# A hybrid gMLP and Mamba-2 encoder step: two RMSNorm scalings moved to ScalarE, the causal convolution split anew between GpSimd and VectorE

## The chip, the cores and the metric

The program runs on all 8 cores of one Trainium2 chip. Each core takes one of the 8 prompt streams (4,096 rows) and 4 of the 32 sample streams (64 rows each); the cores exchange nothing. The metric is the device time of one execution in microseconds, that of the slowest core. Five engines of a core are spoken of: TensorE (PE in the profile, PEld its weight load), VectorE (DVE), ScalarE (ACT), GpSimd (POOL) and SyncE (SP), which issues the transfers.

## The reference, cut to what matters

```
h = rms_norm(x, norm_in_w) @ w_in          # columns: u | v | g_a | z | xBC | dt
a_out = u * (W_s LN(v) + b) * silu(g_a)    # gMLP branch, 8 groups of 128 channels
xBC   = silu(causal depthwise conv, width 4, over 1536 channels, + bias)
y     = ssd_scan(xs, dt, A, B, C) + xs * D # Mamba-2 branch, 16 heads, carried state
b_out = rms_norm(y * silu(z), norm_w)
out   = rms_norm(x + concat(a_out, b_out) @ w_out, norm_f_w)
```

The outputs are the rows of both kinds of stream, the last states of the scan and of the convolution, and the normalised v of the samples.

## The kernel before, in words

A core works through 36 tiles: 32 of 128 rows (its prompt stream) and 4 of 64 rows (its samples). Before them it loads `w_in` and `w_out` from memory in pieces of 128x512, through four staging tiles (`cvA`, `cvB`, `Ft`, `hT`), and ScalarE and VectorE turn the pieces into bf16.

A tile has two halves. `phase1` normalises the input rows `XF` into `H1x`, transposes them into `xT` and multiplies by `w_in` in 12 column groups (three x, d, two each of z, g, u, v). The groups use the two halves of the PSUM tile `P_IP` in turn, so a group starts only when the half is empty again. The three x groups are copied to `xbc_bf`, transposed by TensorE, and copied into `raw` (12 blocks of 128 channels, channels on the partitions). Then the convolution (`mk_conv`) makes `actT` from `raw`: blocks 0 to 3 on GpSimd in 8 instructions (L635 to L642) with `cvA` and `cvB` as its accumulator and product, blocks 4 to 11 on VectorE, each one tensor_scalar (L651) and three scalar_tensor_tensor (L655) into one of four `cvD` pieces; a Silu on ScalarE ends each. The last two groups (v) stay in both halves of `P_IP` until their LayerNorm statistics are known; ScalarE then writes them, scaled, to `cvA` and `cvB` (L601), GpSimd multiplies and adds the LayerNorm weights there (L604, L608), and only that empties `P_IP` for the next tile.

`phase2` of a tile runs the scan and the output. `d_acum` makes the decay terms: transposes to `P_S`, a chain of small VectorE instructions (L739 to L744), the tile `Rfl` (L747 and L750), and a small matmul L753. `d_gmlp` is L710 (reads the LayerNorm's result `H2`), L714, L719. `d_yoff` adds up `Ft` (L823, L826), multiplies it by silu(z) in `F3b` (L828), takes the sum of squares on ScalarE (L830), makes the reciprocal root on ScalarE (L491, L493), scales `Ft` into `H1` (L833); TensorE transposes `H1` (L837), and ScalarE copies it to `bT` (L839). `d_out` multiplies `aT` and `bT` by `w_out` (L862, 32 matmuls), adds the input rows (L867), normalises (L869, L872) and stores. `d_state` carries the state `hT` on (L849 on GpSimd, L852 on VectorE, L855 on ScalarE).

The program text lets phase2 of a tile alternate with phase1 of the next. But the order in which an engine gets its instructions is made by the planner in `Sched.flush`: it takes each instruction's cost from `COST` and its size `n`, walks a clock of its own through all of them, and gives an engine, of the instructions ready at that time, the one with the longest path behind it. The result is fixed when the program is built. At run time each engine works through its queue strictly in order and waits, with semaphores, for what the next instruction needs. So a change of costs (the argument `n=`) moves instructions too.

## Time and profile before

| | us |
|---|---|
| two runs | 2153.16 and 2136.28, median 2144.72 |
| profiled execution, device time | 2125.4 |
| its spans, 8 cores | 2113.8 to 2124.4 |
| core shown | core 3, 2124.4 |
| busy on that core: PE, DVE, ACT, POOL | 1451.2, 1426.7, 1218.6, 708.7 |

The profiled execution is a little shorter than both timed runs. Of its 2,124 us, the first 210 go to the loading of the weights (with the first tile's phase1 inside), some 1,600 to the 32 prompt tiles, and the last 250 to the samples. In the page's 40 slices the prompt part is the long stretch in which PE, DVE and ACT show six to eight tenths and POOL three or four: no engine is full, which is to be read as engines waiting for each other in turn. Where a row ends with brackets, they hold the idle time of that engine before the instruction and what ended it.

### The profile page before, as it was taken

The page shows a single profiled execution, that of the slowest core. Times are in us where ns is not written, and L with a number is a line of the kernel's source. Part 1 is how long each engine was busy: PE and PEld are TensorE (multiplying, and loading weights), DVE is VectorE, ACT ScalarE, POOL GpSimd, SP SyncE. Part 2 cuts the span into 40 slices and gives each one's busy share as a digit, 9 for nine tenths or more (in the row PEclk, how much of TensorE's full clock was granted, in tenths as well). Part 3 has the DMA queues.
Part 4 walks back from the last instruction along what each step waited for, and adds up shares of the span by engine and source line. Part 5 has one row for each costly group of instructions (what it writes and reads, how often), then busy time and mean ns, then how long its engine had stood idle before and what let it go on. Part 6 is the DMA issues. An engine that isn't in the chain of part 4 may idle for free.

```text
span 2124.4 us, 30383 instructions; the slowest of 8 cores (2113.8 to 2124.4 us)
## 1 busy us (share of the span) xinstructions
PE 1451.2 (68%) x8370; PEld 723.8 (34%) x8370; DVE 1426.7 (67%) x2685; ACT 1218.6 (57%) x2114; POOL 708.7 (33%) x574
## 2 busy tenths in 40 slices
PE   1331687777878777777777777877777775584574
PEld 1110233333333333333333333333333332242332
DVE  1232677878777778888888878777778766443452
ACT  0344575666666666666675666667666655434441
POOL 1000433534343334344433434343434333211220
PEclk9765888989999899998889999999999987887785
DMA  1677010100011000000110100010000000101101
GB/s 51 188 206 220 11 40 21 40 31 31 31 40 31 31 31 31 31 31 31 33 42 27 41 30 31 31 39 31 31 31 31 30 26 26 49 8 36 36 11 45
DMA packets 46541, 95.05 MB, mean 45 GB/s; under 512 B 6707, under 2 KB 16971, under 8 KB 46374
## 3 DMA queue, kind: packets, MB, share of 16 engines
q1 hardware_dynamic: 46374, 93.11, 14.6%
q8 instruction: 70, 1.15, 0.2%
q14 instruction: 97, 0.79, 0.1%
HBM read 71.51 MB, written 21.59 MB: 44 GB/s over the span
## 4 chain that ended last, share of the span: by engine, by line
PE 36%; DVE 23%; issue 21%; ACT 11%; DMA 6%; POOL 2%; SPq 1%; DVEq 1%; ACTq 0%; POOLq 0%
PE P_IP L555 23%; DVE cvD L655 7%; PE P_X L862 4%; DVE cvD L651 4%; DVE H L714 3%; DMA Ft<-w_in 2%; DVE hT L852 1%; DVE Rfl L750 1%; DVE H L833 1%; ACT actT L658 1%; ACT L565 1%; DMA Ft<-w_out 1%; PE P_T L622 1%; PE P_Y L812 1%; DVE sm L740 1%
## 5 line engine op out<-in xcount | busy, mean ns | idle before, releaser
L555 PE MATMUL P_IP<-Win,xT 128*128 128x512 bf16 (+2 forms) x3456 | 799.8, 381 | 131.7 <-ACT Win L470 39.5
L555 PEld LDWEIGHTS P_IP<-Win,xT 128*128 128x128 bf16 (+1 forms) x3456 | 328.4, 104 | 502.5 <-issue 216.9
L655 DVE SCALAR_TENSOR_TENSOR cvD<-raw,cst,cvD 128x128 f32<-128x128 bf16 (+1 forms) x864 | 349.8, 460 | 6.2
L651 DVE TENSOR_SCALAR cvD<-raw,cst 128x128 f32<-128x128 bf16 (+1 forms) x288 | 224.1, 799 | 19.8 <-ACT actT L658 17.6
L842 POOL TENSOR_TENSOR H<-H,sm 128x1024 bf16<-128x1024 bf16 (+1 forms) x36 | 68.4, 1900 | 476.5 <-PE P_T L777 397.4
L862 PE MATMUL P_X<-Wout,aT 128*128 128x512 bf16 (+1 forms) x576 | 188.9, 486 | 42.0 <-ACT bT L839 42.0
L638 POOL TENSOR_TENSOR cvB<-raw,cst 128x512 f32<-128x512 bf16 (+1 forms) x108 | 116.2, 1076 | 186.0 <-DVE Wout L476 175.1
L837 PE MATMUL P_T<-identB,H 128*128 128x128 bf16 (+1 forms) x288 | 33.7, 292 | 183.7 <-DVE H L833 170.0
L640 POOL TENSOR_TENSOR cvA<-cvA,cvB 128x512 f32<-128x512 f32 (+1 forms) x108 | 143.9, 1332 | 16.1 <-POOL cvB L638 0.9
L604 POOL TENSOR_TENSOR cvA<-cvA,lnw_bc 128x512 f32<-128x512 f32 (+1 forms) x36 | 67.3, 1869 | 239.5 <-ACT cvA L601 239.5
L862 PE MATMUL P_X<-Wout,bT 128*128 128x512 bf16 (+1 forms) x576 | 144.4, 395 | 0.0
L658 ACT ACTIVATE actT<-cvD,cst 128x128 bf16<-128x128 f32 (+1 forms) x288 | 114.4, 397 | 51.1 <-DVE cvD L655 25.8
L714 DVE SCALAR_TENSOR_TENSOR H<-P_X,cst,F1b 128x128 bf16<-128x128 f32 (+1 forms) x288 | 100.6, 349 | 34.3 <-PE P_X L710 5.3
L849 POOL TENSOR_TENSOR hT<-hT,sm 128x1024 f32<-128x1024 f32 x36 | 68.9, 1913 | 159.7 <-ACT sm L759 91.5
L826 DVE TENSOR_TENSOR Ft<-P_Y,Ft 128x1024 f32<-128x1024 f32 (+1 forms) x36 | 44.0, 1224 | 104.7 <-PE P_T L777 94.6
L862 PEld LDWEIGHTS P_X<-Wout,aT 128*128 128x128 bf16 (+1 forms) x576 | 65.0, 117 | 140.5 <-issue 104.2
L839 ACT COPY bT<-P_T 128x1024 bf16<-128x1024 bf16 (+1 forms) x36 | 34.8, 965 | 116.6 <-PE P_T L837 116.5
L837 PEld LDWEIGHTS P_T<-identB,H 128*128 128x128 bf16 (+1 forms) x288 | 25.8, 133 | 194.7 <-issue 194.3
L567 ACT CAST xbc_bf<-P_IP 128x512 bf16<-128x512 f32 (+1 forms) x108 | 62.7, 581 | 47.9 <-PE P_IP L555 47.3
L710 PE MATMUL P_X<-H,WmT 128*128 128x128 bf16 (+1 forms) x288 | 27.5, 252 | 91.4 <-DVE cvD L655 62.4
L862 PEld LDWEIGHTS P_X<-Wout,bT 128*128 128x128 bf16 (+1 forms) x576 | 61.2, 106 | 82.3 <-issue 26.6
L560 ACT ACTIVATE F1b<-P_IP 128x512 bf16<-128x512 f32 (+1 forms) x72 | 43.0, 597 | 74.5 <-PE P_IP L555 74.0
(189 smaller groups left out, 2749.9 us busy)
## 6 DMA issues: line engine op xcount, KB each, us to landing
XF<-xp SPq DMA_DIRECT2D x32, 512.0 KB, 3.8
Ft<-xp SPq DMA_DIRECT2D x32, 512.0 KB, 3.7
yp<-Ft SPq DMA_DIRECT2D x32, 512.0 KB, 2.7
cvA<-w_in SPq DMA_DIRECT2D x22, 256.0 KB, 3.8
cvB<-w_in SPq DMA_DIRECT2D x22, 256.0 KB, 4.0
Ft<-w_in SPq DMA_DIRECT2D x22, 256.0 KB, 3.7
hT<-w_in SPq DMA_DIRECT2D x22, 256.0 KB, 3.8
cvB<-w_out SPq DMA_DIRECT2D x8, 256.0 KB, 4.0
```

Of the source, the lines that this page charges most:

```text
L555: pe(lambda k=k: nc.tensor.matmul(pst, lhsT=xT[:, k * T:(k + 1) * T], rhs=Win[:, k, c0:c0 + w], start=(k == 0), stop=(k == 7)), [B["xT"], ...
L567: act(lambda: nc.scalar.copy(out=xbt[:T, lc:lc + 512], in_=pst), [ipB], [xbB], n=512)
L604: pool(lambda cv=cv, cs=cs: nc.gpsimd.tensor_tensor(out=cv[:T, 0:512], in0=cv[:T, 0:512], in1=lnw_bc[:T, cs], op=ALU.mult), [cvBf, cB], [c ...
L638: pool(lambda k=k: nc.gpsimd.tensor_tensor(out=tmpv, in0=rawv[:, bs_, k:k + T], in1=wk(k), op=ALU.mult), [B["raw"], cB], [B["cvB"]], n=4 * T)
L640: pool(lambda: nc.gpsimd.tensor_tensor(out=accv, in0=accv, in1=tmpv, op=ALU.add), [B["cvA"], B["cvB"]], [B["cvA"]], n=4 * T)
L651: dve(lambda blk=blk, aj=aj: nc.vector.tensor_scalar(out=aj, in0=rawv[:, blk, 0:T], scalar1=cwb[:, blk, 0:1], scalar2=None, op0=ALU.mult), ...
L655: dve(lambda blk=blk, aj=aj, k=k: nc.vector.scalar_tensor_tensor(out=aj, in0=rawv[:, blk, k:k + T], scalar=cwb[:, blk, k:k + 1], in1=aj, o ...
L658: act(lambda blk=blk, aj=aj: nc.scalar.activation(out=actv[:, blk, :], in_=aj, func=AF.Silu, bias=cwb[:, blk, 4:5]), [aB, cB], [actB], n=T ...
L714: dve(lambda h=h: nc.vector.scalar_tensor_tensor(out=H1[:T, h * 128:(h + 1) * 128], in0=P_X[:T, h * 128:(h + 1) * 128], scalar=bsT[:T, h:h ...
L842: pool(lambda: nc.gpsimd.tensor_tensor(out=v3(H4[:T, :], 64), in0=v3(H4[:T, :], 64), in1=sm[:T, 144:160].unsqueeze(2).to_broadcast([T, 16, ...
L849: pool(lambda: nc.gpsimd.tensor_tensor(out=v3(hT[:, :], 64), in0=v3(hT[:, :], 64), in1=sm[:, 160:176].unsqueeze(2).to_broadcast([128, 16, ...
L862: pe(lambda cg=cg, k=k, src=src, kk=kk: nc.tensor.matmul(P_X[:T, cg * 512:(cg + 1) * 512], lhsT=src[:, kk * T:(kk + 1) * T], rhs=Wout[:, k ...
```

## The change

Seven edits, all inside the tile loop:

1. The scaling of the input rows into `H1x` goes from VectorE to ScalarE (Identity with a scale).
2. The same for the scaling of `Ft` into `H1`.
3. The product of `Ft` and `F3b` goes from VectorE to GpSimd.
4. Convolution blocks 4 and 5 go from VectorE to GpSimd, in 8 more instructions of 128x256 that use `cvA` and `cvB` after blocks 0 to 3 have left them.
5. VectorE has blocks 8 to 11, and then 6 and 7.
6. The planner's costs of the VectorE convolution instructions are doubled.
7. The constant half of `Rfl` is written only when the tile height changes, not in each tile.

```diff
@@ phase1, cA
-                dve(lambda: nc.vector.tensor_scalar(out=H1x[:T, :], in0=XF[:T, :], scalar1=sm[:T, 1:2], scalar2=None,
-                                                    op0=ALU.mult), [B["XF"], B["rs1"]], [B["H1x"]], n=600)
+                act(lambda: nc.scalar.activation(out=H1x[:T, :], in_=XF[:T, :], func=AF.Identity, scale=sm[:T, 1:2]),
+                    [B["XF"], B["rs1"]], [B["H1x"]])
@@ phase1, convolution (was mk_conv(c), with the pool part fixed to blocks 0 to 3)
+            def mk_conv_pool(b0, nb):
+                def f():
+                    bs_ = slice(b0, b0 + nb)
+                    accv = v3(cvA[:, 0:nb * T], T)
+                    tmpv = v3(cvB[:, 0:nb * T], T)
...
+                    act(lambda: nc.scalar.activation(out=actv[:, bs_, :], in_=accv, func=AF.Silu), [B["cvA"]], [actB],
+                        n=nb * T, tab="silu")
+            def mk_conv_dve(blks, final):
+                def f():
+                    for blk in blks:
+                        j = blk % 4
...
-                                                                               op0=ALU.mult), [B["raw"], cB], [aB], n=T // 2)
+                                                                           op0=ALU.mult), [B["raw"], cB], [aB], n=T)
...
-                                    op0=ALU.mult, op1=ALU.add), [B["raw"], aB, cB], [aB], n=T)
+                                op0=ALU.mult, op1=ALU.add), [B["raw"], aB, cB], [aB], n=2 * T)
@@
-                    chunks += [mk_convT(0, 8), mk_convT(8, 12), mk_conv(0), mk_conv(1), mk_conv(2)]
+                    chunks += [mk_convT(0, 8), mk_convT(8, 12), mk_conv_pool(0, 4), mk_conv_pool(4, 2), mk_conv_dve((8, 9, 10, 11, 6, 7), True)]
@@ phase2, d_acum
-                dve(lambda: nc.vector.tensor_copy(out=Rv[32:64], in_=RmB[32:64, :].unsqueeze(2).to_broadcast([32, 16, T])),
-                    [cB], [B["Rfl"]])
+                if rstate.get("T") != T:
+                    rstate["T"] = T
+                    dve(lambda: nc.vector.tensor_copy(out=Rv[32:64], in_=RmB[32:64, :].unsqueeze(2).to_broadcast([32, 16, T])),
+                        [cB], [B["Rfl"]])
@@ phase2, d_yoff
-                dve(lambda: nc.vector.tensor_tensor(out=Ft[:T, :], in0=Ft[:T, :], in1=F3t[:T, :], op=ALU.mult),
-                    [B["Ft"], F3B], [B["Ft"]])
+                pool(lambda: nc.gpsimd.tensor_tensor(out=Ft[:T, :], in0=Ft[:T, :], in1=F3t[:T, :], op=ALU.mult),
+                     [B["Ft"], F3B], [B["Ft"]])
@@
-                dve(lambda: nc.vector.tensor_scalar(out=H1[:T, :], in0=Ft[:T, :], scalar1=sm[:T, 11:12], scalar2=None,
-                                                    op0=ALU.mult), [B["Ft"], B["rs2"]], [B["H1"]], n=600)
+                act(lambda: nc.scalar.activation(out=H1[:T, :], in_=Ft[:T, :], func=AF.Identity, scale=sm[:T, 11:12]),
+                    [B["Ft"], B["rs2"]], [B["H1"]])
```

The planner lays out the prompt tiles anew. Before, the order repeated over two tiles; now it repeats over one. The lines in the rows below are those of the kernel in question: in the changed kernel, L543 is before's L542, L545 is L544, L556 is L555, L602 is L601, L605 and L609 are L604 and L608, L661 is L658, L713 is L710, L758 is L753, L800 is L795, L842 and L844 are L837 and L839, L854 is L849, L867 is L862, L874 is L869.

**ScalarE, around the emptying of `P_IP`.** Before, one tile:

```order
L644 ACTIVATE actT0<-cvA 128x512 [waits s_pool]
L601 ACTIVATE cvA<-P_IP,sm 128x512 [waits s_act,s_dve]
L601 ACTIVATE cvB<-P_IP,sm 128x512
L658 ACTIVATE actT0<-cvD,cst 128x128
L658 ACTIVATE actT0<-cvD,cst 128x128 [waits s_act] x3
L855 CAST hTb<-hT 128x1024 [waits s_dve]
L544 COPY xT<-P_T 128x1024 [waits s_pe]
L869 ACTIVATE H1,sm<-Ft 128x1024 [waits s_dve]
```

Now:

```order
L644 ACTIVATE actT1<-cvA 128x512 [waits s_pool]
L545 COPY xT<-P_T 128x1024 [waits s_pe]
L800 ACTIVATE H3a<-P_Y 128x1024 [waits s_pe]
L874 ACTIVATE H1,sm<-Ft 128x1024 [waits s_dve]
L491 ACTIVATE sm<-sm,cst 128x1 [waits s_act]
L493 ACTIVATE sm<-sm 128x1 [waits s_act]
L602 ACTIVATE cvB<-P_IP,sm 128x512 [waits s_pool]
L644 ACTIVATE actT1<-cvA 128x256 [waits s_pool]
L602 ACTIVATE cvA<-P_IP,sm 128x512 [waits s_act]
```

The two instructions that empty `P_IP` stood ahead of the copy of the next tile's `xT`; now they stand behind it, behind the exponential of the decay (L800) and behind the output normalisation (L874, L491, L493), with the Silu of blocks 4 and 5 between them.

**GpSimd, between the two parts of the convolution**, now (before, L642 was followed at once by L604):

```order
L642 TENSOR_TENSOR cvA<-cvA,cvB 128x512 [waits s_pool]
L638 TENSOR_TENSOR cvB<-raw,cst 128x256
L854 TENSOR_TENSOR hT<-hT,sm 128x1024 [waits s_dve,s_act]
L635 TENSOR_TENSOR cvA<-raw,cst 128x256 [waits s_pool,s_act]
L640 TENSOR_TENSOR cvA<-cvA,cvB 128x256 [waits s_pool]
```

The decay of the state `hT` (L854) stands inside the second part, and waits for ScalarE and VectorE.

**TensorE, around the output projection.** Before:

```order
L837 MATMUL P_T<-identB,H 128x128 [waits s_act,s_dve]
L837 MATMUL P_T<-identB,H 128x128 x7
L862 MATMUL P_X<-Wout,aT 128x512 [waits s_act]
L862 MATMUL P_X<-Wout,aT 128x512 x7
L862 MATMUL P_X<-Wout,bT 128x512 x8
```

Now:

```order
L842 MATMUL P_T<-identB,H 128x128 x7
L758 MATMUL P_S<-sm,onesF 128x16 [waits s_dve]
L867 MATMUL P_X<-Wout,aT 128x512 [waits s_act]
L867 MATMUL P_X<-Wout,aT 128x512 x7
L867 MATMUL P_X<-Wout,bT 128x512 x8
```

A small matmul that waits for VectorE (L758) has come to stand between the transposes and the output projection.

## Rows read from the trace of the kernel before

**Rows 1.** Page, sections 1: the span, and busy time by engine.
```profile
span 2124.4 us, 30383 instructions; the slowest of 8 cores (2113.8 to 2124.4 us)
PE 1451.2 (68%) x8370; PEld 723.8 (34%) x8370; DVE 1426.7 (67%) x2685; ACT 1218.6 (57%) x2114; POOL 708.7 (33%) x574
```
**Rows 2.** Windows: length; busy PE, PEld, DVE, ACT, POOL; clock, DMA share, GB/s.
```profile
0.00:210.00 210.00, 54.70 (x176) 24.81 (x176) 49.98 (x120) 62.86 (x100) 7.52 (x35) 0.75 0.60 167
701.90:1200.00 498.10, 385.37 (x2269) 188.68 (x2268) 394.95 (x723) 327.94 (x562) 202.31 (x152) 0.90 0.10 33
```
**Rows 3.** Timeline of DVE (start us, duration us, instruction): four of the 36 L826.
```profile
245.72 1.23 DVE L826 TENSOR_TENSOR Ft<-P_Y,Ft 128x1024 f32<-128x1024 f32 x1 [3.14 <-PE P_T L777]
...
646.30 1.23 DVE L826 TENSOR_TENSOR Ft<-P_Y,Ft 128x1024 f32<-128x1024 f32 x1 [2.18 <-PE P_T L777]
...
697.15 1.23 DVE L826 TENSOR_TENSOR Ft<-P_Y,Ft 128x1024 f32<-128x1024 f32 x1 [4.80 <-PE P_T L777]
...
1639.84 1.23 DVE L826 TENSOR_TENSOR Ft<-P_Y,Ft 128x1024 f32<-128x1024 f32 x1 [2.18 <-PE P_T L777]
```
**Rows 4.** Waits, core 3: who waited for whom, total us, times, longest.
```profile
PE P_T L837 <- DVE H L833: 170.0, 29, 7.1
...
PE P_X L710 <- DVE cvD L655: 62.4, 14, 5.0
```
**Rows 5.** Timeline of PE: out-projection and first x groups of two tiles.
```profile
660.95 1.01 PE L837 MATMUL P_T<-identB,H 128*128 128x128 bf16 x8 [6.22 <-DVE H L833]
663.21 3.57 PE L862 MATMUL P_X<-Wout,aT 128*128 128x512 bf16 x8 [1.25 <-ACT bT L839]
...
670.17 1.89 PE L862 MATMUL P_X<-Wout,bT 128*128 128x512 bf16 x8
...
676.24 7.03 PE L555 MATMUL P_IP<-Win,xT 128*128 128x512 bf16 x24
...
727.56 5.67 PE L555 MATMUL P_IP<-Win,xT 128*128 128x512 bf16 x16
```
**Rows 6.** Timeline of DVE: convolution with POOL busy, and with POOL idle (last).
```profile
651.42 0.88 DVE L651 TENSOR_SCALAR cvD<-raw,cst 128x128 f32<-128x128 bf16 x1
...
659.05 1.75 DVE L833 TENSOR_SCALAR H<-Ft,sm 128x1024 bf16<-128x1024 f32 x1
660.72 2.38 DVE L655 SCALAR_TENSOR_TENSOR cvD<-raw,cst,cvD 128x128 f32<-128x128 bf16 x5
...
675.65 3.23 DVE L655 SCALAR_TENSOR_TENSOR cvD<-raw,cst,cvD 128x128 f32<-128x128 bf16 x12
```
**Rows 7.** Timeline of POOL: first and last of the 8 convolution instructions, LayerNorm, decay.
```profile
651.18 1.04 POOL L635 TENSOR_TENSOR cvA<-raw,cst 128x512 f32<-128x512 bf16 x1 [2.94 <-ACT raw L625]
...
660.39 1.31 POOL L642 TENSOR_TENSOR cvA<-cvA,cst 128x512 f32<-128x512 f32 x1
...
674.38 1.27 POOL L608 TENSOR_TENSOR H<-cvB,lnb_bc 128x512 bf16<-128x512 f32 x1
...
697.12 1.90 POOL L842 TENSOR_TENSOR H<-H,sm 128x1024 bf16<-128x1024 bf16 x1 [15.27 <-PE P_T L777]
```
**Rows 8.** Groups by line and shape: busy us, mean ns; idle us before.
```profile
L640 POOL TENSOR_TENSOR cvA<-cvA,cvB 128x256 f32<-128x256 f32 x12 | 9.6, 797 | 1.7
...
L644 ACT ACT_TABLE_LOAD x32 | 41.1, 1283 | 0.9 <-POOL cvA L642 0.3
```
**Rows 9.** Timeline of ACT: pieces whose durations the sum uses.
```profile
670.09 0.77 ACT L601 ACTIVATE cvB<-P_IP,sm 128x512 f32<-128x512 f32 x1
...
675.90 1.06 ACT L869 ACTIVATE H<-Ft 128x1024 bf16<-128x1024 f32 x1
...
677.65 1.01 ACT L795 ACTIVATE H3a<-P_Y 128x1024 bf16<-128x1024 f32 x1
...
704.94 1.03 ACT L584 ACTIVATE H1x<-P_IP 128x1024 bf16<-128x1024 f32 x1 [1.21 <-PE P_IP L555]
...
708.60 0.30 ACT L491 ACTIVATE sm<-sm,cst 128x1 f32<-128x1 f32 x1
```

More of the change, by code:

```diff
@@ L501, in build_nc @@
         W = [B["WinA"], B["WinD"]]
+        rstate = {}
         def phase1(i, tt, next_load):
@@ new lines, in f @@
+                    bs_ = slice(b0, b0 + nb)
+                    accv = v3(cvA[:, 0:nb * T], T)
+                    tmpv = v3(cvB[:, 0:nb * T], T)
+                    wk = lambda k: cwb[:, bs_, k:k + 1].to_broadcast([128, nb, T])
+                    pool(lambda: nc.gpsimd.tensor_tensor(out=accv, in0=rawv[:, bs_, 0:T], in1=wk(0), op=ALU.mult),
+                         [B["raw"], cB], [B["cvA"]], n=nb * T)
+                    for k in (1, 2, 3):
+                        pool(lambda k=k: nc.gpsimd.tensor_tensor(out=tmpv, in0=rawv[:, bs_, k:k + T], in1=wk(k), op=ALU.mult),
+                             [B["raw"], cB], [B["cvB"]], n=nb * T)
+                        pool(lambda: nc.gpsimd.tensor_tensor(out=accv, in0=accv, in1=tmpv, op=ALU.add),
+                             [B["cvA"], B["cvB"]], [B["cvA"]], n=nb * T)
@@ new lines, in f @@
+                    pool(lambda: nc.gpsimd.tensor_tensor(out=accv, in0=accv, in1=wk(4), op=ALU.add), [B["cvA"], cB], [B["cvA"]],
+                         n=nb * T)
+                    act(lambda: nc.scalar.activation(out=actv[:, bs_, :], in_=accv, func=AF.Silu), [B["cvA"]], [actB],
+                        n=nb * T, tab="silu")
+                return f
+            def mk_conv_dve(blks, final):
+                def f():
+                    for blk in blks:
+                        j = blk % 4
+                        aj = cvD[:, j * 128:j * 128 + T]
+                        aB = B["cvD%d" % j]
+                        dve(lambda blk=blk, aj=aj: nc.vector.tensor_scalar(out=aj, in0=rawv[:, blk, 0:T],
+                                                                           scalar1=cwb[:, blk, 0:1], scalar2=None,
+                                                                           op0=ALU.mult), [B["raw"], cB], [aB], n=T)
+                        for k in (1, 2, 3):
+                            dve(lambda blk=blk, aj=aj, k=k: nc.vector.scalar_tensor_tensor(
+                                out=aj, in0=rawv[:, blk, k:k + T], scalar=cwb[:, blk, k:k + 1], in1=aj,
+                                op0=ALU.mult, op1=ALU.add), [B["raw"], aB, cB], [aB], n=2 * T)
+                        act(lambda blk=blk, aj=aj: nc.scalar.activation(out=actv[:, blk, :], in_=aj, func=AF.Silu,
+                                                                        bias=cwb[:, blk, 4:5]), [aB, cB], [actB],
+                            n=T, tab="silu")
+                    if final:
```

30 lines of the change are left out of this document (removed).

## The prediction

> **What bounds the kernel now.** I read the busy shares first: no engine of core 3 is busy for more than 68% of the span, and GpSimd for 33% [rows 1]. The windows say where: in the prompt part TensorE and VectorE work 77 to 79% of the time, at a granted clock of 0.90, while the transfers take a tenth; only the first 210 us are full of transfers [rows 2]. So the tile loop is a ring of waits, and what counts is its period. VectorE's L826, once in a tile, gives it: 28 periods from 245.72 to 1639.84 are 49.8 us each [rows 3]. The waits say which links leave TensorE idle: L837 waited 170 us for VectorE's scaling L833 (5.9 us each time), L710 62 us for the convolution on VectorE [rows 4]. Both are instructions that are not slow themselves but stand in VectorE's queue among the convolution. That is where the change cuts.
>
> I split a tile at two marks. **Leg 1** runs from the end of L826 to the first x group of the next tile on TensorE: 676.24 - 647.53 = 28.7 us and 727.56 - 698.38 = 29.2 us, mean 29.0 [rows 3, 5]. **Leg 2** is the rest: 49.8 - 29.0 = 20.8 us.
>
> **The change in leg 1, link by link** (us after the end of L826, now L831).
>
> *Product on GpSimd.* L847 runs beside L831 and ends at 0.7 (1.90 us, [rows 7]). The product with F3b then takes between 1.9 us (L842, one operand broadcast) and 2.5 us (two halves at 1.27, as L608) [rows 7]; two full operands are like L608, so 2.3. Ready at 3.1.
>
> *Root and scaling on ScalarE.* Square and its read 1.25, table load 1.28, Ln and Exp 0.6, scaling 1.06 (as the Square of the same size) [rows 8, 9]: 7.3. TensorE's transposes start at 7.4 where they started 13.4 after L826 [rows 3, 5]. Six microseconds are won here, and this is the gain that the change has.
>
> *How much of it reaches the output projection.* Two things stand in front of L867. The copy bT is behind three passes of ScalarE (L585, L587, L537; 704.94 to 708.60, 3.7 us [rows 9]): it ends at 12.0. And L758 in TensorE's queue waits for VectorE's L744, which stands behind four convolution blocks. These cost, with GpSimd busy beside them, 651.42 to 663.10 less the 1.75 of L833, so 9.9 us for 16 instructions; the same kind with GpSimd idle go 12 in 3.23 us [rows 6]. GpSimd will be as busy (its 8 instructions last 10.5 us [rows 7]), so I take the 9.9: VectorE starts at about 3, is through at 12.9, and with two small instructions, one of them held as the first in rows 6 (0.88), L744 and L758 are done at 14.0. Bounds: 12.0 if the convolution ran free (then bT decides), 15.5 if it were held more. The projection began 15.7 after L826 in the tile shown [rows 3, 5]. So of six microseconds about one and a half arrives.
>
> *To the x groups.* 32 matmuls take 663.21 to 672.06, 8.85 us [rows 5]: 22.9. Transposes of H1x and the four decay matmuls are about 1.8 us (matmuls of 512 columns go at 0.29 us in the x24 row, the transposes 0.6): 24.7, xT being ready just before. Here before started the x groups. Now P_IP is still full, because ScalarE's two evictions stand behind L800 and L874. L800 is an exponential after L644's Silu: load 1.28 and 1.01; L874 to L493 1.8; the first L602 0.77; gaps 0.3 [rows 8, 9]: 5.2 us. The first x group starts at **29.9**, 0.9 later than before, although all before it was earlier.
>
> At this place the Trainium skill's page "ScalarE: Activation LUTs", section "What ACT_TABLE_LOAD costs", would charge more: 1283 ns of load and about 1380 ns of drain for each switch. Two loads lie between xT and the second eviction, so by it a tile would be 2.8 us longer and the sum 2366. In the rows the load is 1283 ns and the instruction behind it is not preceded by such a drain, so the sum stays with 1.28.
>
> *GpSimd's queue.* L854 stands inside blocks 4 and 5 and waits for L764, thus for VectorE's L762, behind L857 and the 2 us of Rfl: about 20. With 1.9 for L854 and then six instructions at 0.8 [rows 7, 8], the last read of cvB is at 26.5 and blocks 4 and 5 end at 27.2, before ScalarE asks for them (29.1 and 29.9). That wait is covered, with some 2.5 us to spare.
>
> **Leg 2.** From 20.8 us: TensorE has one group of 8 matmuls more before the next L831 (eight instead of seven, from the order; 1.8 us, about the 1.89 in rows 5), which before filled idle time of leg 1. L713 (the gMLP mix) is in this leg now: 0.6. And it waits: the second L602 ends at 29.9 + 1.28 + 0.4 (a Silu on 256 columns, my estimate from the widths in rows 9) + 0.77 = 32.4, then three LayerNorm instructions of GpSimd at 1.27 [rows 7] make 36.3, while TensorE is through with two x groups at 34.8: 1.5. Sum 24.7.
>
> **What costs nothing.** The two blocks taken off VectorE (half of the second batch, whose 12 fast instructions alone are 3.23 us [rows 6]) and L833, the H1x scaling and the Rfl half no longer run there, some 8 us of VectorE in a tile. But behind its first batch VectorE now waits for L867, then for L493, then for ScalarE's L661; what covers the saving is the ScalarE chain, and it would come out only if that chain were gone. ScalarE gets 2.1 us of scaling and two more table loads (2.6 us); only those between xT and L602 are on the path.
>
> **The sum.** A tile: 29.9 + 24.7 = 54.6, so 4.8 more than 49.8. 28 periods: +134. The last three prompt tiles, same loop: +14. Before the first tile, blocks 4 and 5 on GpSimd (seven instructions at 0.8) and a Silu load: +7. The 64-row tiles hang on their own loads; I leave them at 0 (10 either way). 2125.4 + 155 = 2280 on the profiled execution's time. The two runs shown, 2136 and 2153, lie above that execution by 0.5 to 1.3%; I add 5 and forecast **2285 us**. With 12.0 instead of 14.0 at the projection and no wait of L713, a tile is 51.1 and the time 2172; with 15.5 and a wait of 3, it is 57.6 and 2374.
>
> **The rivals.**
>
> *A, as above*, 0.70, own range 2200 to 2360.
>
> *B, no change.* TensorE idles (498.1 - 385.4) / 10 = 11.3 us of a tile [rows 2]; less 5.9 before L837, 1.25 before L862 and 62.4 / 32 = 2.0 before L710 [rows 4, 5], some 2 are left for leg 2. If the groups, coming later, find ScalarE ready and those 2 us go, and L713's wait shrinks with them, leg 2 is about 21.0, a tile 50.9, the time 2125 + 31 x 1.1 + 7 = 2166. For it: TensorE's 385 of 498 us [rows 2] leave room. Against it: ScalarE has more to do in leg 2, not less. 0.14.
>
> *C, faster.* The evictions of P_IP do not hold the x groups. Then VectorE's relief counts: projection at 12.1, its end at 21.0, transposes and copy of xT 1.8, x groups at 22.8; leg 2 without the wait 23.2; a tile 46.0, time 2125 - 31 x 3.8 + 7 = 2014. It needs L602 within 0.2 us of xT and L744 before 12 us. For it: the large wait in rows 4. Against it: the order of ScalarE's queue, which does not depend on time. 0.08.
>
> *D, slower still.* VectorE's last eight convolution instructions (blocks 6 and 7) run beside GpSimd's LayerNorm. If each were held for a whole GpSimd instruction, they would end with GpSimd's 5.1 us and not in the 3 that I allow; L717 and the z groups move by 2.3: 31 x 2.3 = 71, time 2356. For it: rows 6 show a factor of three between busy and idle GpSimd. Against: in the same rows VectorE gets two or three through per GpSimd instruction. 0.08. The Trainium skill has this as a rule ("SBUF — State Buffer", section "Who interferes with whom"): whichever of the two engines starts first has the shared port pair for the whole instruction, the other blocks; and "Perfetto Trace Analysis", section "Optimizing Scalar/DVE Operations", says that moving work between those two might not help. The slow and fast convolution in rows 6 agree with a hold of this kind.
>
> **Numbers.** 2% either side of 2144.7, about what can be told from no change here, is 2102 to 2188. Slower by over 2%: A and D, 0.78. Within: B, 0.14. Faster: C, 0.08. The range 2145 to 2360 holds nearly all of A, B and half of D.
>
> **What would show it.** Right: in the changed trace the period of L831 is 54 to 55; TensorE's L842 starts some 7 us after L831, L867 at 14 waiting for L758's VectorE; TensorE's longest new wait is P_IP for ScalarE's L602, 5 us per tile; L713 waits for L609. Wrong: x groups directly behind xT (C), or a period near 50 with the P_IP wait present (B, leg 2 shorter), or L602 waiting for GpSimd instead of for its own queue (then GpSimd is the bound, and the time is above 2360).

## The result: 8.9% slower, and the profile after

| | before | after |
|---|---|---|
| median of the runs, us | 2135.39 (10 runs) | 2329.21 (11 runs) |
| spans of the 8 cores, us | 2113.8 to 2124.4 | 2305.8 to 2317.4 |
| granted clock of TensorE, by core | 0.847 to 0.861 | 0.816 to 0.835 |

The ratio of the two is 1.0893, 95% interval 1.0847 to 1.0938. The forecast was 2285 in a range of 2145 to 2360, slower with 0.78. Medians, here and below, are over all executions, while the ratios leave out those in which the cores of one die show a lower clock and run some per cent longer (2411 us in the worst case here).

Page of the changed kernel: span and busy times, against [rows 1]. VectorE gave up 198 us of work, GpSimd took 224, ScalarE 153, and TensorE, with the same 8,370 matmuls, is busy 61 us longer.

```profile
span 2317.4 us, 29770 instructions; the slowest of 8 cores (2305.8 to 2317.4 us)
PE 1512.2 (65%) x8370; PEld 734.0 (32%) x8370; DVE 1229.0 (53%) x2255; ACT 1371.6 (59%) x2214; POOL 932.4 (40%) x898
```

Windows of the same kernel, columns as in [rows 2]: in half a millisecond of the prompt part TensorE does 1,955 matmuls instead of 2,269, at a clock of 0.84 instead of 0.90.

```profile
701.00:1200.00 499.00, 351.63 (x1955) 166.67 (x1953) 302.25 (x534) 325.77 (x518) 236.73 (x216) 0.84 0.09 29
```

Timeline of VectorE: L831, the successor of L826 in [rows 3]. From the first to the last of these rows lie 28 periods of 56.8 us each (before 49.8). They make 196 us more than before, and the span grew by 193: the first L831 comes 3 us later, and the stretch from the 29th L831 to the last, the 36th (three prompt tiles, then the samples), is 6 shorter, 449.3 us.

```profile
249.14 1.23 DVE L831 TENSOR_TENSOR Ft<-P_Y,Ft 128x1024 f32<-128x1024 f32 x1 [3.25 <-PE P_Y L817]
...
1500.98 1.23 DVE L831 TENSOR_TENSOR Ft<-P_Y,Ft 128x1024 f32<-128x1024 f32 x1 [3.25 <-PE P_Y L817]
...
1557.88 1.23 DVE L831 TENSOR_TENSOR Ft<-P_Y,Ft 128x1024 f32<-128x1024 f32 x1 [3.25 <-PE P_Y L817]
...
1838.92 1.23 DVE L831 TENSOR_TENSOR Ft<-P_Y,Ft 128x1024 f32<-128x1024 f32 x1 [3.25 <-PE P_Y L817]
```

Waits of the changed kernel (columns as in [rows 4]). The two waits of before for VectorE are gone, and two others are now the largest ones of TensorE:

```profile
PE P_S L758 <- DVE sm L744: 206.2, 32, 6.8
PE P_IP L556 <- ACT cvB L602: 190.8, 31, 41.2
```

One of the 31 waits for L602, that of 41.2 us, is in the first tile, where the kernel before waits 31.8; the other 30 are 5.0 us each. What is left of the old ones is L842's wait for ScalarE (69.0 us, 2.4 in a tile) and L713's for GpSimd (25.3 us). The two new ones are seen one after the other in TensorE's timeline of the tile that begins at 1500.98 (against [rows 5]):

```profile
1509.60 0.61 PE L842 MATMUL P_T<-identB,H 128*128 128x128 bf16 x8 [2.42 <-ACT H L838]
1517.04 0.58 PE L758 MATMUL P_S<-sm,onesF 128*128 128x16 f32 x2 [6.83 <-DVE sm L744]
1517.45 3.57 PE L867 MATMUL P_X<-Wout,aT 128*128 128x512 bf16 x8
...
1526.85 0.61 PE L543 MATMUL P_T<-identB,H1x 128*128 128x128 bf16 x8
...
1533.71 6.50 PE L556 MATMUL P_IP<-Win,xT 128*128 128x512 bf16 x16 [4.98 <-ACT cvB L602]
1540.60 0.61 PE L713 MATMUL P_X<-H,WmT 128*128 128x128 bf16 x8 [0.39 <-POOL H L609]
```

VectorE in the same tile, against [rows 6]: the four convolution blocks in front of L744 run from 1504.01 to 1516.37, 16 instructions in 12.4 us. The second batch comes late, behind ScalarE's L661, and then needs 4.1 us.

```profile
1504.01 1.08 DVE L654 TENSOR_SCALAR cvD<-raw,cst 128x128 f32<-128x128 bf16 x1
...
1511.25 5.12 DVE L658 SCALAR_TENSOR_TENSOR cvD<-raw,cst,cvD 128x128 f32<-128x128 bf16 x8
1516.29 0.21 DVE L743 CAST sm<-smb 64x128 f32<-64x128 bf16 x1
1516.61 0.28 DVE L744 TENSOR_TENSOR sm<-P_S,sm 64x128 f32<-64x128 f32 x1
...
1537.55 0.29 DVE L654 TENSOR_SCALAR cvD<-raw,cst 128x128 f32<-128x128 bf16 x1 [3.31 <-ACT actT L661]
```

GpSimd, against [rows 7]: the product L833, the first of the eight instructions of blocks 0 to 3, the decay L854 inside blocks 4 and 5, their end, and the last of the LayerNorm.

```profile
1502.88 2.12 POOL L833 TENSOR_TENSOR Ft<-Ft,F3b 128x1024 f32<-128x1024 f32 x1
1504.97 1.04 POOL L635 TENSOR_TENSOR cvA<-raw,cst 128x512 f32<-128x512 bf16 x1
...
1522.80 1.90 POOL L854 TENSOR_TENSOR hT<-hT,sm 128x1024 f32<-128x1024 f32 x1 [6.84 <-ACT sm L764]
...
1529.61 0.61 POOL L642 TENSOR_TENSOR cvA<-cvA,cst 128x256 f32<-128x256 f32 x1
...
1539.13 1.32 POOL L609 TENSOR_TENSOR H<-cvB,lnb_bc 128x512 bf16<-128x512 f32 x1
```

Groups by shape, against [rows 8]: ScalarE's table loads at the Silu, now two in a tile, and the convolution's scalar_tensor_tensor on VectorE, which is 473 ns in the mean in the kernel before (768 of them, 321.1 us).

```profile
L658 DVE SCALAR_TENSOR_TENSOR cvD<-raw,cst,cvD 128x128 f32<-128x128 bf16 x576 | 361.6, 683 | 7.1 <-DVE cvD L654 0.5
...
L644 ACT ACT_TABLE_LOAD x65 | 83.4, 1283 | 7.2 <-POOL cvA L642 6.0
```

ScalarE, against [rows 9]: the chain from `xT` to the first eviction. Behind the copy only the load waits, 0.26 us; the rest is all work.

```profile
1527.55 1.01 ACT L545 COPY xT<-P_T 128x1024 bf16<-128x1024 bf16 x1 [2.95 <-PE P_T L543]
1528.82 1.28 ACT L800 ACT_TABLE_LOAD   x1 [0.26 <-PE P_Y L798]
1530.11 1.02 ACT L800 ACTIVATE H3a<-P_Y 128x1024 bf16<-128x1024 f32 x1
1531.03 1.05 ACT L874 ACTIVATE H<-Ft 128x1024 bf16<-128x1024 f32 x1
...
1532.79 0.78 ACT L602 ACTIVATE cvB<-P_IP,sm 128x512 f32<-128x512 f32 x1
```

### The profile page after: what moved, and what is told of

Same layout as the page of the kernel before. It is cut to its first block, busy times and chain, and to the rows that moved or that the text cites. A ratio compares the mean times of both kernels' runs of the same rounds, so it can differ in the third digit from the quotient of the medians.

```text
span 2317.4 us, 29770 instructions; the slowest of 8 cores (2305.8 to 2317.4 us)
## 1 busy us (share of the span) xinstructions
PE 1512.2 (65%) x8370; PEld 734.0 (32%) x8370; DVE 1229.0 (53%) x2255; ACT 1371.6 (59%) x2214; POOL 932.4 (40%) x898
## 3 DMA queue, kind: packets, MB, share of 16 engines
q1 hardware_dynamic: 46374, 93.11, 13.4%
## 4 chain that ended last, share of the span: by engine, by line
PE 38%; DVE 19%; ACT 17%; issue 16%; DMA 6%; POOL 3%; SPq 1%; DVEq 0%; ACTq 0%; POOLq 0%
PE P_IP L556 15%; PE P_X L867 13%; DVE cvD L658 7%; DVE cvD L654 6%; DVE H L717 4%; ACT actT L661 2%; ACT L644 2%; DMA Ft<-w_in 2%; POOL H L609 2%; ACT L577 1%; ACT H L874 1%; ACT H3a L800 1%; ACT H3b L800 1%; ACT cvA L602 1%; ACT L566 1%
## 5 line engine op out<-in xcount | busy, mean ns | idle before, releaser
L556 PE MATMUL P_IP<-Win,xT 128*128 128x512 bf16 (+2 forms) x3456 | 847.1, 401 | 301.1 <-ACT cvB L602 190.8
L556 PEld LDWEIGHTS P_IP<-Win,xT 128*128 128x128 bf16 (+1 forms) x3456 | 338.8, 106 | 730.8 <-issue 486.9
L658 DVE SCALAR_TENSOR_TENSOR cvD<-raw,cst,cvD 128x128 f32<-128x128 bf16 (+1 forms) x648 | 386.4, 650 | 8.0 <-DVE cvD L654 0.5
L638 POOL TENSOR_TENSOR cvB<-raw,cst 128x512 f32<-128x512 bf16 (+2 forms) x216 | 178.3, 825 | 194.9 <-DVE Wout L476 174.0
L654 DVE TENSOR_SCALAR cvD<-raw,cst 128x128 f32<-128x128 bf16 (+1 forms) x216 | 168.2, 780 | 136.4 <-ACT actT L661 132.4
L640 POOL TENSOR_TENSOR cvA<-cvA,cvB 128x512 f32<-128x512 f32 (+2 forms) x216 | 214.9, 995 | 31.8 <-POOL cvB L638 1.3
L867 PE MATMUL P_X<-Wout,aT 128*128 128x512 bf16 (+1 forms) x576 | 187.4, 485 | 8.5 <-ACT bT L844 8.5
L854 POOL TENSOR_TENSOR hT<-hT,sm 128x1024 f32<-128x1024 f32 x36 | 69.4, 1928 | 272.9 <-ACT sm L764 207.0
L758 PE MATMUL P_S<-sm,onesF 128*128 128x16 f32 (+1 forms) x72 | 19.6, 351 | 206.2 <-DVE sm L744 206.2
L867 PE MATMUL P_X<-Wout,bT 128*128 128x512 bf16 (+1 forms) x576 | 151.5, 410 | 0.0
L872 DVE TENSOR_TENSOR Ft<-P_X,Ft 128x1024 f32<-128x1024 f32 (+1 forms) x36 | 44.1, 1224 | 162.0 <-PE P_X L867 162.0
L877 DVE SCALAR_TENSOR_TENSOR Ft<-Ft,sm,nf_bc 128x1024 f32<-128x1024 f32 (+1 forms) x36 | 47.2, 1311 | 146.0 <-ACT sm L493 146.0
L831 DVE TENSOR_TENSOR Ft<-P_Y,Ft 128x1024 f32<-128x1024 f32 (+1 forms) x36 | 44.1, 1224 | 113.5 <-PE P_Y L817 113.5
L661 ACT ACTIVATE actT<-cvD,cst 128x128 bf16<-128x128 f32 (+1 forms) x216 | 85.0, 393 | 32.0 <-DVE cvD L658 15.5
L867 PEld LDWEIGHTS P_X<-Wout,aT 128*128 128x128 bf16 (+1 forms) x576 | 71.3, 128 | 100.0 <-issue 65.9
L605 POOL TENSOR_TENSOR cvB<-cvB,lnw_bc 128x512 f32<-128x512 f32 (+1 forms) x36 | 57.3, 1593 | 92.6 <-ACT cvB L602 90.9
L835 ACT ACTIVATE H<-Ft 128x1024 bf16<-128x1024 f32 (+1 forms) x36 | 38.0, 1056 | 88.9 <-POOL Ft L833 88.9
L867 PEld LDWEIGHTS P_X<-Wout,bT 128*128 128x128 bf16 (+1 forms) x576 | 62.1, 108 | 85.3 <-issue 34.8
```

What stands on the lines that cost most here:

```text
L556: pe(lambda k=k: nc.tensor.matmul(pst, lhsT=xT[:, k * T:(k + 1) * T], rhs=Win[:, k, c0:c0 + w], start=(k == 0), stop=(k == 7)), [B["xT"], ...
L605: pool(lambda cv=cv, cs=cs: nc.gpsimd.tensor_tensor(out=cv[:T, 0:512], in0=cv[:T, 0:512], in1=lnw_bc[:T, cs], op=ALU.mult), [cvBf, cB], [c ...
L638: pool(lambda k=k: nc.gpsimd.tensor_tensor(out=tmpv, in0=rawv[:, bs_, k:k + T], in1=wk(k), op=ALU.mult), [B["raw"], cB], [B["cvB"]], n=nb * T)
L640: pool(lambda: nc.gpsimd.tensor_tensor(out=accv, in0=accv, in1=tmpv, op=ALU.add), [B["cvA"], B["cvB"]], [B["cvA"]], n=nb * T)
L654: dve(lambda blk=blk, aj=aj: nc.vector.tensor_scalar(out=aj, in0=rawv[:, blk, 0:T], scalar1=cwb[:, blk, 0:1], scalar2=None, op0=ALU.mult), ...
L658: dve(lambda blk=blk, aj=aj, k=k: nc.vector.scalar_tensor_tensor(out=aj, in0=rawv[:, blk, k:k + T], scalar=cwb[:, blk, k:k + 1], in1=aj, o ...
```

## The experiments

Twelve kernels, each compared with the kernel before on its own chip. "Loop" is the period of L831 (or its successor) over 28 tiles; before it is 49.8, after 56.8 us.

| kernel | edits in it | us | ratio, 95% | loop |
|---|---|---|---|---|
| e1 | all but 6 | 2377.9 | 1.112 [1.103, 1.122] | 58.1 |
| e2 | 1, 2, 3, 7 | 2137.6 | 0.999 [0.996, 1.002] | 51.2 |
| e3 | 4, 5, 6 | 2221.1 | 1.037 [1.032, 1.041] | 53.0 |
| e4 | all, evictions first | 2263.4 | 1.058 [1.052, 1.065] | 54.7 |
| e5 | all, gate late | 2274.7 | 1.064 [1.059, 1.070] | 55.1 |
| e7 | all, gate early | 2226.1 | 1.039 [1.033, 1.045] | 53.2 |
| e6 | all, e4 and e7 | 2211.4 | 1.034 [1.031, 1.037] | 52.7 |
| e10 | all, GpSimd's blocks 0 to 3 mostly left out | 2205.8 | 1.033 [1.029, 1.037] | 53.9 |
| e8 | 2, 7 | 2074.9 | 0.971 [0.968, 0.974] | 47.9 |
| e9 | 1, 2, 7 | 2097.6 | 0.983 [0.979, 0.986] | 48.6 |
| e11 | 1, 2, 3, 7, gate early | 2074.6 | 0.971 [0.967, 0.976] | 49.3 |
| e12 | 2, 3, 7, gate early | 2067.9 | 0.968 [0.963, 0.972] | 48.4 |

In e4 to e7, e11 and e12 a function at the end of the program rearranges the planner's finished queues, and the waits are made from the new order. "The gate" is L758, the small matmul in front of the output projection.

**e1, the planner's costs put back (edit 6 undone).** One of two lines:

```diff
-                                op0=ALU.mult, op1=ALU.add), [B["raw"], aB, cB], [aB], n=2 * T)
+                                op0=ALU.mult, op1=ALU.add), [B["raw"], aB, cB], [aB], n=T)
```

> The changed kernel with edit 6 alone undone: the planner's costs of VectorE's convolution instructions are half as large again. Theory A (the loss is where the planner puts ScalarE's evictions of P_IP, behind xT, L800 and L874, once blocks 4 and 5 share cvA and cvB): the built order keeps L602 behind these three, so the time stays near 2329, between 2300 and 2350. Rival R1 (the doubled costs moved the queues, and the rest of the change is sound): the time comes back to 2160 or below.

Neither: slower than the change by 49 us. TensorE's wait at L758 for VectorE's L744 grew from 206 to 296 us. VectorE's queue is no better or worse there: the same 16 convolution instructions stand in front of L744. But the planner now puts L758 in front of the transposes L842, so the small matmul holds these too. TensorE in e1, L831 having ended at 1470.83:

```profile
1485.45 0.58 PE L758 MATMUL P_S<-sm,onesF 128*128 128x16 f32 x2 [9.66 <-DVE sm L744]
1485.87 1.01 PE L842 MATMUL P_T<-identB,H 128*128 128x128 bf16 x8
1488.13 3.57 PE L867 MATMUL P_X<-Wout,aT 128*128 128x512 bf16 x8 [1.25 <-ACT bT L844]
```

The transposes start 15.0 us after L831 instead of 7.4, and the projection 17.3 after it instead of 15.2. So the doubled costs are the one part of edits 4 to 6 that helps, and the place of one small matmul is where it shows; other queues differ too.

**e2, the convolution as before (edits 4 to 6 undone).** The main line; the costs of edit 6 go back too:

```diff
-mk_conv_pool(0, 4), mk_conv_pool(4, 2), mk_conv_dve((8, 9, 10, 11, 6, 7), True)]
+mk_conv_pool(0, 4), mk_conv_dve((4, 5, 6, 7), False), mk_conv_dve((8, 9, 10, 11), True)]
```

> The changed kernel with edits 4, 5 and 6 undone: blocks 4 to 11 on VectorE again and blocks 0 to 3 on GpSimd, both scalings still on ScalarE, the product still on GpSimd, the constant half of Rfl still written once. Theory A: in the built order both L602 stand ahead of the copy of xT again, the wait of 5 us before the x groups goes, and with the scaling off VectorE's queue the time is at or below that of before: 2080 to 2150. Rival R2 (the loss comes from the work moved to ScalarE and GpSimd in edits 1 to 3, its table loads and the later product): it stays at 2230 or above.

As my theory had it: without the split the loss is gone. But nor is there a gain. TensorE's timeline in e2, from 6.6 us after the end of L831 (1177.69) on:

```profile
1184.33 0.61 PE L842 MATMUL P_T<-identB,H 128*128 128x128 bf16 x8
1192.95 0.58 PE L758 MATMUL P_S<-sm,onesF 128*128 128x16 f32 x2 [8.01 <-DVE sm L744]
...
1204.53 3.61 PE L556 MATMUL P_IP<-Win,xT 128*128 128x512 bf16 x16
```

The transposes are as early as the change wanted them, the gate then waits 8 us for VectorE, and the x groups find `P_IP` empty. Of the two legs of the prediction leg 1 is 26.8 us instead of 29.0, and leg 2 24.4 instead of 20.8. The loop is 1.4 us longer than before; the stretch from the 29th to the last L831 is 417 us, not 456, and that makes the totals equal again.

**e3, the split alone on the kernel before.** Its diff is the middle part of the change's, on the old kernel.

> The kernel before with edits 4, 5 and 6 alone: blocks 4 and 5 on GpSimd in cvA and cvB, scalings, product and Rfl as before. In the built order both L601 stand ahead of the copy of xT here, unlike in the changed kernel. Theory A (it is the place of the evictions behind xT and L800 that costs, and the longer GpSimd work is covered): within 2% of before, 2110 to 2190. Rival R5 (blocks 4 and 5 on GpSimd cost by themselves, through GpSimd's longer queue in front of the evictions and through longer waits of VectorE for GpSimd): 2230 or above.

Between the two, and slower by 3.7%: I had the split, with the order that the planner makes of it, too cheap. Waits of e3: the second part of the convolution on GpSimd cannot begin until the Silu has read `cvA` (5.4 us each time), and ScalarE's eviction into `cvB` waits for GpSimd.

```profile
PE P_T L839 <- DVE H L835: 248.5, 30, 8.4
POOL cvA L634 <- ACT actT L643: 187.9, 35, 12.2
...
ACT cvB L601 <- POOL cvA L639: 98.7, 30, 5.3
```

The first row is the wait of [rows 4] for VectorE's scaling, 170 us there, 248 here, and at least a part of that is order: in the tile of e3 that begins at 1101.11 the scaling stands behind 14 of the 16 instructions of the first convolution batch, before behind 11 and 10 of them. In this tile and the next leg 1 is 28.2 us, not longer than before, and leg 2 23.7 and 25.6, so what e3 loses it loses in leg 2. Since edit 6 and the planner's new queues are in e3 too, the 3.7% is not the price of the moved work alone; no run holds the old order with the moved work.

**e4, the evictions first.** Queues of the change, moved:

```diff
 ScalarE
-L545 L800 L874 L491 L493 L602 L644 L602 L661 x4
+L545 L602 L644 L602 L661 x4 L800 L874 L491 L493
 VectorE
-L877 (blocks 6 and 7)
+(blocks 6 and 7) L877
```

> The changed kernel, all instructions the same; only the built order of two engines is edited in the prompt tiles. ScalarE: behind the copy of xT come L602, L644, L602 and the four L661, and only then L800, L874, L491, L493 (before: the other way round). VectorE: L877 goes behind blocks 6 and 7. Theory A, from the changed kernel's timeline: L602 can start when GpSimd has read cvB for the last time, 27.3 us after L831 instead of 30.6, so x groups start 3.3 us earlier, one table load is saved, and L717 ends 2.7 us earlier: a tile 2.5 to 3 us shorter, 2235 to 2255. Rival R3 (TensorE would only wait elsewhere, for L713 or for L568 behind L874): under 0.7 us a tile, 2310 or above.

The direction holds, 66 us of it; 8 us outside the range. TensorE in e4:

```profile
1261.00 0.58 PE L758 MATMUL P_S<-sm,onesF 128*128 128x16 f32 x2 [6.83 <-DVE sm L744]
...
1274.45 5.30 PE L556 MATMUL P_IP<-Win,xT 128*128 128x512 bf16 x16 [2.52 <-ACT cvB L602]
...
1282.01 2.07 PE L556 MATMUL P_IP<-Win,xT 128*128 128x512 bf16 x16 [1.40 <-ACT xbc_bf L568]
```

Of 4.98 us of waiting 2.52 stay in this tile (2.0 in the mean of the 30 in the loop; the eviction behind `xT`), and 1.40 come back behind it, since ScalarE now copies the x groups later.

**e5, the gate late.** TensorE's queue: L758 behind the 32 L867 instead of in front of them.

> The changed kernel with one small matmul moved: L758 stands behind the 32 matmuls of the output projection (L867) instead of ahead of them, in the prompt tiles. In the timeline of the changed kernel L867 waits for it until 15.2 us after L831 while bT is ready at 11.6, so the projection starts 3.5 us earlier. Theory A (ScalarE's chain and its queue decide when P_IP is empty): L760, L763 and L764 now wait for the end of the projection, ScalarE's L644 and xT behind them come only 1 us earlier than now, so a tile gains about 1 us: 2285 to 2310. Rival R4 (VectorE's convolution in front of L744 is the bound): all 3.5 us come off the tile, about 2220.

54 us, more than I expected and less than the rival: a late gate lets the projection start when `bT` is there, but gives the decay terms to the tile later: GpSimd's L854 waits 238.9 us for L764 instead of 207.0, and P_IP's wait for L602 rises from 190.8 to 253.4 us.

**e7, the gate early.** VectorE's queue:

```diff
-(blocks 8 to 11) L743 L744 L745 L747 L857 L589 L591 L593 L750 L757 L760 L598 L762
+L743 L744 L745 L747 (blocks 8 to 11) L589 L591 L593 L857 L598 L760 L762 L750 L757
```

> The changed kernel, same instructions, one piece of VectorE's built order edited: L743, L744, L745, L747 ahead of the first convolution batch instead of behind it, and L760 and L762 ahead of L750. So L758 no longer holds the projection, and what waits for L758's result comes early too (in e5_gate_moved it came late). Theory A: L867 starts when bT is ready, 3.5 us earlier, xT and all of ScalarE's chain behind it 4 us earlier: 2195 to 2230. Rival R3 (ScalarE's queue in front of xT, from L595 to L644, holds xT anyway, since L595 waits for the end of the convolution batch): as e5_gate_moved, 2260 to 2290.

103 us less than the change, in the range. The four small instructions last 1.1 us together in the change; they had stood behind 12.4 us of convolution.

**e6, both moves.**

> The changed kernel, same instructions, three pieces of the built order edited: the evictions of P_IP directly behind xT and L877 behind blocks 6 and 7, as in e4_evict_first, and on VectorE the four small instructions L743, L744, L745, L747 ahead of the convolution's first batch, with L760 and L762 ahead of L750. Theory A: the early start of the projection (3.5 us) and the early eviction do not add up fully, since L602 then waits for GpSimd's last read of cvB, at about 25.5 us after L831: x groups at 26.4 instead of 31.5, a tile about 52, 2165 to 2205. If both gains added up (3.5 + 2.6 us) it would be 2140 or below.

Just outside the range, and far from additive (66 and 103 would be 169; it is 118). The next wait is there at once. ScalarE in e6:

```profile
1185.76 0.78 ACT L602 ACTIVATE cvB<-P_IP,sm 128x512 f32<-128x512 f32 x1 [2.51 <-POOL cvA L640]
```

With its own queue cleared, the eviction waits for GpSimd, which still reads `cvB` for blocks 4 and 5. So 5.5 of the 8.9 points are the order. The 3.4 that stay are not the price of the split, near as they are to e3's 3.7: what edits 1, 2, 3 and 7 bring is in them as well, and e11 below shows how much that is.

**e10, GpSimd's instructions made thin.** Same order on all engines. GpSimd's eight instructions for blocks 0 to 3 work on 8 of each block's 128 columns and leave out the other 120, so this kernel's results are not those of the reference; it is there for its times. One line of the edit:

```diff
-                    accv = v3(cvA[:, 0:nb * T], T)
+                    acc_ = v3(cvA[:, 0:nb * T], T)[:, :, 0:W_]    # W_ = 8 for blocks 0 to 3
```

> The changed kernel, in the same order on every engine, but GpSimd's eight instructions for blocks 0 to 3 work on 8 of each block's 128 columns only, so most of that part of the convolution is left out. Hold theory (VectorE's first 16 convolution instructions last 12.4 us because GpSimd's eight large instructions run beside them): they go down to 5 to 8 us, L744 is done 4 to 7 us earlier, the projection starts when bT is there (11.8 after L831 instead of 15.2), and the period falls by 3 to 4 us, the time to 2190 to 2240. Rival H0, the batch is that long by itself (dependent instructions one after another): it stays at 11 to 12.4 us, the projection at 15, the time at 2300 or above.

The hold theory in every term but one, the loop (2.9 us shorter, for 3 to 4). VectorE of e10, L831 having ended at 1438.18:

```profile
1439.98 1.08 DVE L654 TENSOR_SCALAR cvD<-raw,cst 128x128 f32<-128x128 bf16 x1
...
1443.02 2.54 DVE L658 SCALAR_TENSOR_TENSOR cvD<-raw,cst,cvD 128x128 f32<-128x128 bf16 x8
1445.48 0.21 DVE L743 CAST sm<-smb 64x128 f32<-64x128 bf16 x1
```

The same 16 instructions take 5.6 us instead of 12.4; the last eight 2.54 instead of 5.12. TensorE of e10:

```profile
1446.22 0.37 PE L758 MATMUL P_S<-sm,onesF 128*128 128x16 f32 x2
1449.92 3.57 PE L867 MATMUL P_X<-Wout,aT 128*128 128x512 bf16 x8 [3.33 <-ACT bT L844]
...
1466.27 6.54 PE L556 MATMUL P_IP<-Win,xT 128*128 128x512 bf16 x16 [4.99 <-ACT cvB L602]
```

The gate waits for nothing, the projection starts at 11.7 when `bT` is there, and the wait for L602 stays at 4.99: it does not depend on GpSimd's first eight instructions, but on ScalarE's queue, as the prediction said.

**e8, edits 2 and 7 alone.** Two hunks of the change's diff on the kernel before.

> The kernel before with edits 2 and 7 alone: the scaling of Ft into H1 on ScalarE, the constant half of Rfl written once. The planner lays TensorE's queue so that the small matmul L756 stands behind the output projection. Theory (the scaling was queued behind VectorE's convolution, and this wait of 5.9 us a tile goes; what ate the gain in the change is the gate L758 and the split): transposes L840 start about 8 us after L829 instead of 13.4, and with the gate out of the way 2 to 4 us of it arrive: 2010 to 2085. Rival R7, the gain is taken back by ScalarE, which has another microsecond in front of bT and the evictions: 2110 to 2160.

2.9% faster, in the slower half of the range and clear of the rival. Edits 2 and 7 were not run one without the other, so how the gain is shared between them is open. Here the planner itself puts the gate behind the projection. TensorE of e8, L829 having ended at 1022.53:

```profile
1029.29 0.62 PE L840 MATMUL P_T<-identB,H 128*128 128x128 bf16 x8
1034.08 3.19 PE L865 MATMUL P_X<-Wout,aT 128*128 128x512 bf16 x7 [4.17 <-ACT sm L491]
...
1043.72 0.35 PE L756 MATMUL P_S<-sm,onesF 128*128 128x16 f32 x2
1046.16 1.89 PE L556 MATMUL P_IP<-Win,xT 128*128 128x512 bf16 x7 [0.43 <-ACT xT L545]
```

Leg 1 is 23.6 us instead of 29.0, and leg 2 grows from 20.8 to 24.3 (47.9 less 23.6): of 5.4 us won, 1.9 arrive.

**e9, edits 1, 2 and 7.**

> The same with edit 1 too (the input rows scaled on ScalarE), so edits 1, 2 and 7. Theory: VectorE's H1x scaling was off the path that starts the projection, and on ScalarE it stands in front of xT, 1.06 us; within 1% of the kernel with edits 2 and 7, 2010 to 2100. Rival R8, it is as in the kernel with edits 1, 2, 3 and 7 (2137.6), so edit 1 costs what edit 2 brings: 2120 to 2160.

At the edge of the range, and not within the 1% of e8: with edit 1 it is 0.983 [0.979, 0.986], without it 0.971 [0.968, 0.974]. Whether that is the microsecond on ScalarE or the order that the planner makes of it is not separated. And adding edit 3 to this kernel (that is e2) costs another 1.6%: with it the planner puts the gate in front of the projection, where e9 has it behind (at 1051.52, the projection from 1042.69 on). e11, with edit 3 and the gate early, is at 0.971, so the place of the gate is worth more than that.

**e11, e2 with the gate early.** On e2, VectorE's L744, L745 and L747 ahead of the first convolution batch, and the small instructions behind it as in e7.

> e2_conv_back with VectorE's built order edited in the same way: L744, L745, L747 ahead of the first convolution batch, L598, L760 and L762 ahead of L750. Its timeline shows L758 waiting 8 us a tile for L744 while bT is ready 4.7 us before the projection starts. Theory A: projection 4.7 us earlier, xT (behind L602, which waits for the LayerNorm statistics on VectorE) 2.7 us earlier: a tile of 48.5 instead of 51.2, 2040 to 2090, faster than before. Rival R6 (ScalarE's queue or the second leg takes it back): 2110 or above.

2074.6 us, 2.9% faster than the kernel before, as expected, and 2.8 points below e2 by nothing but the order of a few small instructions. In the tile that begins at 1136.13 leg 1 is 23.7 us (the x groups start at 1161.05) and leg 2 24.9. With e6 this prices the split where the gate is out of the way in both: 1.034 against 0.971, 6.3 points. The planner's other queues differ between the two as well.

**e12, the same without edit 1** (and L742 and L743 moved too).

> Edits 2, 3 and 7 alone (the convolution and edit 1 as before), with VectorE's five small instructions for the gate L758 (L742 to L747) moved ahead of its first convolution batch. Against the 2074.6 us of the kernel with edits 1, 2, 3 and 7 and the same move (comparison kernel 2139). Theory (edit 1 puts 1.06 us in front of xT on ScalarE, where the kernel with edits 1, 2 and 7 lost 23 us to the one with edits 2 and 7): some 0.7 us a tile less, 2045 to 2068, the fastest of the set. Rival R9 (with the gate away TensorE is near its own limit, 72% busy, and edit 1 is hidden): 2069 to 2085.

2067.9, the lowest of all, on the border of the two expectations. Its interval overlaps those of e8 and e11, so whether edit 1 costs anything here is left open, and these three share the place of the best version, about 3% below before and 11% below the change.

## Why the prediction was right, and where its terms were off

The mechanism was right: the transposes come early, little of it reaches the projection, and the x groups wait 5 us for evictions that now stand behind other work of ScalarE. The sizes (us after the end of L831; measured in the tile from 1500.98, whose L831 ends at 1502.21):

| step | said | measured |
|---|---|---|
| product on GpSimd ready | 3.1 | 2.8 |
| transposes L842 start | 7.4 | 7.4 |
| `bT` ready | 12.0 | 11.6 |
| first convolution batch on VectorE starts | 3 | 1.8 |
| it lasts | 9.9 | 12.4 |
| projection starts | 14.0 (12.0 to 15.5) | 15.2 |
| projection lasts | 8.85 | 9.6 |
| ScalarE chain from `xT` to the x groups | 5.2 | 5.2 |
| x groups start (leg 1) | 29.9 | 31.5 |
| L713 waits for L609 | 1.5 | 0.4 |
| leg 2 | 24.7 | 25.4 |
| tile | 54.6 | 56.9 |

**Product, root and scaling** hold within 0.3 us; L833 takes 2.12 where I had 2.3. But I measured the gain against one tile of before, in which the transposes start 13.4 and the projection 15.7 us after L826. In the other tile of [rows 3], whose L826 ends at 698.38, they start at 710.46 and 712.72, 12.1 and 14.3 after it:

```profile
712.72 3.57 PE L862 MATMUL P_X<-Wout,aT 128*128 128x512 bf16 x8 [1.25 <-ACT bT L839]
```

Against the mean of the two, 15.0, the projection of the changed kernel (15.2) is not earlier at all: of 5.4 us won at the transposes nothing arrives, where I had one and a half.

**The first batch** is the term of leg 1 that was most off; that it starts 1.2 us earlier than said took back half of it. I read 9.9 us from a tile where GpSimd ran the same eight instructions, and where VectorE's last few were free of them. In the change GpSimd goes with hardly a break from the product L833 through these eight and into the first instruction of blocks 4 and 5, 1502.88 to 1515.96, and VectorE's batch lies beside that from 1504.01 to 1516.3. By groups, a SCALAR_TENSOR_TENSOR of 128x128 is 683 ns in the mean, 418 in e10 and 473 before. With a quarter of VectorE's convolution gone (768 instructions instead of 1,024) its busy time for it fell from 534.0 to 517.9 us only; in e3, which moves the same blocks but not the product, to 428.0. So what VectorE gave to GpSimd came back for the most part as slower work on VectorE. e10 shows that the batch is slow because GpSimd works beside it, but it thins the eight instructions that GpSimd had before, so it does not say which of the moved pieces added the 2.5 us. The Trainium skill has the rule ("SBUF — State Buffer", section "Who interferes with whom"): a VectorE instruction with two inputs in SBUF contends with a GpSimd instruction that reads SBUF. e10 agrees: 12.4 us against 5.6.

**The projection** took 9.6 for 8.85: its first 16 matmuls ran at a lower clock, 0.57 from 1517.45 to 1523.40. In the tile that I had read it was 0.65 over the first 16; in the other tile of before it is 0.56 and the projection takes 9.7. So the term was off by the choice of the tile, and that the idling at the gate (6.8 us) makes it longer is not shown.

**The ScalarE chain** was exact: L545 ends at 1528.56, the x groups start at 1533.71. e4 shows the cause, since with the evictions moved more than half of the wait goes; GpSimd, which is through with `cvB` 2.6 us before L602, is not in it. On the price of a switch, the rows show a load of 1283 ns and the next instruction 0.01 us behind its end (1528.82 + 1.28, then 1530.11). The Trainium skill ("ScalarE: Activation LUTs", section "What ACT_TABLE_LOAD costs") adds some 1380 ns of drain to each; in this kernel's rows the drain is not there, and the 1.28 that the sum used was right.

**GpSimd's queue** was covered as said: L854 at 20.6 (said 20), blocks 4 and 5 done at 28.0 (said 27.2), 2.6 us ahead of L602. It is a cover of that order only: in e6 it is gone and 2.51 us of waiting appear.

**Leg 2.** The wait of L713 was nearly nothing, since the two x groups before it took 6.50 us where I had let them go at 4.9. It comes to the same place, and that is luck. Of the 4.6 us that leg 2 grew, one more group is 1.8, L713 and its wait 1.0, and the slow x groups 0.8 more than before (6.50 for 5.67, [rows 5]; an estimated 1.3 more than in the other tile there, where 24 take 7.03 and the last eight of them 1.8 at the rate of the later rows); the last 1.0 I could not place. Nor is this sum proof of its parts: leg 2 is 24.4 in e2, 24.3 in e8 and 24.9 in e11, where the convolution is not split and the first x groups run at full clock (3.61 us in e2). In e3, which has the old scalings and the split, it is 23.7 and 25.6. So most of its growth comes with every new order that the planner made, whichever edits are in, and what in the order does it, beyond the group that changed legs, is open.

**What costs nothing.** VectorE's relief did stay hidden, as said: with 198 us less work on VectorE the loop got longer. But I called the samples zero, and the last four periods of L831, from 2021.48 on, add up to 266.8 us where they were 282.6, so the samples gained some 16. The three prompt periods ahead of them cost 10 (182.6 for 172.9) where I had 14, and the start 3 instead of 7.

**The sum.** Said 134 + 14 + 7 = 155 on 2125; measured 196 - 6 + 3 = 193. The period accounts for it, 7.0 against 4.8 us a tile; in the tile of the table 1.6 of the 2.3 us too little are in leg 1. The loop took 62 us more than said, and the start, the last prompt tiles and the samples together 24 less, so that part of the error cancelled.

**The rivals.** B fell, since leg 2 did not shrink. C, no hold of the x groups by the evictions, is nearly what e2 and e11 are; even in e11 a loop is 49.3, not 46.0, since legs 1 and 2 are 23.7 and 24.9 there where C had 22.8 and 23.2. D was half right: the last eight convolution instructions took 4.1 us beside LayerNorm, between my 3 and D's 5.1; what made them late, though, was ScalarE's Silu in front of them (3.31 us). What I did not have among the rivals is that the split with its order would cost on the kernel before too, e3, and that edits 2 and 7 alone gain, e8.
